# Adding up the adaLN modulation in the first section instead of the third mixer of a hybrid decoder block

## The chip, the cores and the metric

The kernel runs on 8 cores of one Trainium2 chip. Each core computes the output rows of its own 128 of the 1024 tokens. The metric is the device time in microseconds (us) of the slowest core. PE is TensorE, DVE VectorE, ACT ScalarE, POOL GpSimd, and SP the engine whose queue issues most DMAs.

## The reference

One layer of a conditioned decoder trunk. Six modulation vectors come from the conditioning vector c. The first two shift and scale the normalised input; the last four (a gate for the mixers, shift, scale and gate for the FFN) are used only at the end.

```python
c_act = jax.nn.silu(c)
mod = (c_act @ ada_w[l] + ada_b[l])[:, None, :]
sh_mix, sc_mix, gt_mix, sh_ffn, sc_ffn, gt_ffn = jnp.split(mod, 6, axis=-1)
h = rmsnorm(x, norm_mix[l]) * (1.0 + sc_mix) + sh_mix
x = x + gt_mix * hybrid_mixer(h, w_in[l], ...)
h = rmsnorm(x, norm_ffn[l]) * (1.0 + sc_ffn) + sh_ffn
x = x + gt_ffn * swiglu(h, w_ffn_up[l], w_ffn_down[l])
```

hybrid_mixer projects h with w_in and runs three causal mixers beside each other: GLA (4 heads), mLSTM (4 heads) and gated DeltaNet (8 heads, a short convolution, and per chunk of 64 tokens the inverse of a 64x64 lower triangular matrix). Their outputs are gated, summed and projected with w_out.

## The kernel before

The program has three sections with a barrier of all engines between them: the first (0 to about 484 us) holds the prologue, GLA (kind 0) and mLSTM (kind 1); the second (to 1002) the gated DeltaNet, called the third mixer here; the third w_out and the FFN. Products in full precision are made as three matmuls of a high and a low part (`hi`, `lo`).

**Section 1.** The order of work is a list, `plan`, written out by hand (L258 to L345): every engine walks the same list and does its part of each item, PE in `pe_part`, DVE in `dve_part`. The keys of each kind come in two groups (g 0 and 1) of eight steps, s 0 to 7; steps 0 to 6 build the state of the tokens before the core's own. In such a key step PE makes the key product (L398, 24 matmuls); DVE weights it into kw_f (L683 for the mLSTM), adds it to k_acc (L688, L690) and, after ACT's copy kw_hi, subtracts to kw_lo (L692); POOL makes ht_lo (L787). PE then waits for kw_lo and adds the outer product to the state (L469, item `outer`). PE's item after key step s is the outer product of step s - 1. Between the steps stand parts of the own tokens' heads (own0, own0x, own1, own2: L727 to L767 on DVE) and weight units of the own tokens (L404), whose 1 MB each SP loads in `stream_sp` (L841) in the order of their use, each when its slot is free.

**Section 2.** A greedy planner, `interleave` (L1256), orders it when the program is built. Its strands are the recurrence, the linear systems, `ends`, the convolution, the projection, and `modulation`, each a list of items with engines, assumed durations and due items; in every turn the planner takes the item that can begin first, by its own clocks, corrected by the table WEIGHT (L1237 and the lines ahead of it). All engines walk the resulting `d_plan`. The projection's items `d_proj` are pieces of PE work (L1333, three matmuls each over a range of k). For head h, `d_a` makes the products of the keys (PE L1358, DVE a_t L1567); `d_blk` sends the 16x16 diagonal blocks of a_t through DRAM to POOL (SP L1733, POOL L1667), which inverts them in 30 small steps (L1677, L1680), and sends the result back (POOL L1681); `d_inv` fetches it (SP L1740) and transposes it on DVE (xm, L1572); `d_p` with v = 0 is PE's first product with it (L1388), `d_q` the next, and so on by levels 16, 32, 64. I call the way from a_t to L1572 a leg. The recurrence has eight steps per head (L1413, L1418, L1426 on PE; d_rhs L1627 and state_d L1645 on DVE).

**The sums.** The last four modulation vectors are added up as c_act @ ada_w on DVE: 4 x 1024 columns in 8 pieces of 512, each the sum over 8 row blocks. Each of the 64 items `d_mod` takes one block of 128x512 (256 KB) in a slot `mod_raw` (two slots), multiplied by a column of c_act: the first of eight writes `mod_acc` (L1639), the others add to it (L1641). After the eighth, `d_store` stores mod_acc to DRAM (SP L1748); the next first one waits until that store has landed. SP loads each block when its slot is free (L1713). The planner spreads the 64 over section 2.

## Time and profile before

| | us |
|---|---|
| median of three runs | 1157.98 (1151.65 to 1212.48) |
| the profiled execution | 1155.54 |
| its span, core 4 (the slowest) | 1153.8 |
| spans of the other cores | 1140.6 to 1151.9 |
| section 1, section 2, section 3 in the span | 0 to 484, 484 to 1002, 1002 to 1153.8 |

The profile is of one execution on its slowest core. "Busy" adds up the instructions of an engine; the number in brackets behind an instruction of a timeline is the idle time of its engine before it, with the instruction or DMA that ended it. Matmul ends are modelled, so matmuls that run one after another overlap in the records; the distance of two starts is the time of one.

### The profile page before, as it was taken

The page shows a single profiled execution, that of the slowest core. Times are in us where ns is not written, and L with a number is a line of the kernel's source. Part 1 is how long each engine was busy: PE and PEld are TensorE (multiplying, and loading weights), DVE is VectorE, ACT ScalarE, POOL GpSimd, SP SyncE. Part 2 cuts the span into 40 slices and gives each one's busy share as a digit, 9 for nine tenths or more (in the row PEclk, how much of TensorE's full clock was granted, in tenths as well). Part 3 has the DMA queues.
Part 4 walks back from the last instruction along what each step waited for, and adds up shares of the span by engine and source line. Part 5 has one row for each costly group of instructions (what it writes and reads, how often), then busy time and mean ns, then how long its engine had stood idle before and what let it go on. Part 6 is the DMA issues. An engine that isn't in the chain of part 4 may idle for free. (4 is left out here: it accounts for less than half of the span.)

```text
span 1153.8 us, 16289 instructions; the slowest of 8 cores (1140.6 to 1153.8 us)
## 1 busy us (share of the span) xinstructions
PE 1022.7 (89%) x6129; PEld 868.1 (75%) x6129; DVE 537.3 (47%) x886; ACT 439.2 (38%) x849; POOL 276.0 (24%) x374
## 2 busy tenths in 40 slices
PE   6879999998999999589979978998988889689997
PEld 2356898997999998467768767887877877468885
DVE  0382533325652352346366746574757644242333
ACT  2242533323423222137555455554556421012223
POOL 1001222212212210032525152425243230002222
PEclk9888999999999999879889897899898855589999
DMA  9841213224134355143233123231211139198970
GB/s 275 253 133 37 74 37 110 73 74 146 38 110 147 110 176 153 46 119 101 71 90 92 61 63 83 58 109 47 81 48 44 33 96 322 53 311 258 307 238 19
DMA packets 138434, 135.43 MB, mean 117 GB/s; under 512 B 27234, under 2 KB 119906, under 8 KB 138099
## 3 DMA queue, kind: packets, MB, share of 16 engines
q1 hardware_dynamic: 137844, 133.34, 38.4%
q0 software_dynamic: 512, 1.05, 0.3%
q8 instruction: 49, 0.80, 0.3%
q14 instruction: 29, 0.24, 0.1%
HBM read 130.70 MB, written 3.67 MB: 116 GB/s over the span
## 5 line engine op out<-in xcount | busy, mean ns | idle before, releaser
L1333 PE MATMUL bank<-hT_hi,dw_hi 128*128 128x512 f32 (+1 forms) x320 | 132.2, 413 | 16.7 <-POOL dw_lo L1658 15.8
L404 PE MATMUL bank<-raw,own_t 128*128 128x256 f32 x576 | 133.4, 386 | 1.3 <-DVE own_sq L776 1.3
L1333 PE MATMUL bank<-hT_lo,dw_hi 128*128 128x512 f32 (+1 forms) x320 | 123.1, 385 | 0.0
L404 PEld LDWEIGHTS bank<-raw,own_t 128*128 128x128 f32 x576 | 110.1, 194 | 17.0 <-issue 1.6
L1333 PE MATMUL bank<-hT_hi,dw_lo 128*128 128x512 f32 (+1 forms) x320 | 122.8, 384 | 0.0
L787 POOL TENSOR_TENSOR ht_lo<-h_rows,ht_hi 128x1024 fp32r<-128x1024 f32 x28 | 68.2, 2435 | 219.4 <-ACT ht_hi L564 219.4
L1658 POOL TENSOR_TENSOR dw_lo<-dw_raw,dw_hi 128x1024 fp32r<-128x1024 f32 x24 | 61.5, 2563 | 147.4 <-ACT dw_hi L1442 147.1
L1876 PE MATMUL bank<-t_raw,aT 128*128 128x256 f32 x416 | 96.2, 386 | 0.0
L1876 PEld LDWEIGHTS bank<-t_raw,aT 128*128 128x128 f32 x416 | 80.1, 195 | 13.4 <-issue 2.4
L1333 PEld LDWEIGHTS bank<-hT_hi,dw_hi 128*128 128x128 f32 x320 | 64.1, 200 | 26.7 <-POOL dw_lo L1658 16.5
L398 PE MATMUL bank<-w_hi,hT_hi 128*128 128x256 f32 x256 | 76.2, 298 | 0.0
L1333 PEld LDWEIGHTS bank<-hT_hi,dw_lo 128*128 128x128 f32 x320 | 64.0, 200 | 12.0
L398 PE MATMUL bank<-w_lo,hT_hi 128*128 128x256 f32 x256 | 72.4, 283 | 0.0
L398 PE MATMUL bank<-w_hi,hT_lo 128*128 128x256 f32 x256 | 72.3, 283 | 0.0
L1333 PEld LDWEIGHTS bank<-hT_lo,dw_hi 128*128 128x128 f32 x320 | 64.4, 201 | 7.9
L2037 POOL TENSOR_TENSOR tw_lo<-t_raw,tw_hi 128x1024 fp32r<-128x1024 f32 x11 | 27.2, 2477 | 179.7 <-ACT tw_hi L1945 179.7
L469 PE MATMUL bank<-kw_hi,ht_hi 128*128 128x256 f32 x224 | 66.5, 297 | 2.1 <-DVE kw_lo L692 2.1
L469 PE MATMUL bank<-kw_lo,ht_hi 128*128 128x256 f32 x224 | 63.4, 283 | 0.0
L469 PE MATMUL bank<-kw_hi,ht_lo 128*128 128x256 f32 x224 | 63.3, 283 | 0.0
L398 PEld LDWEIGHTS bank<-w_hi,hT_hi 128*128 128x128 f32 x256 | 48.9, 191 | 5.3 <-issue 4.3
L1535 DVE SCALAR_TENSOR_TENSOR k_f<-conv_in,conv_w,k_f 128x1024 f32<-128x1024 f32 x24 | 44.3, 1848 | 11.1 <-ACT k_f L1467 10.3
L398 PEld LDWEIGHTS bank<-w_hi,hT_lo 128*128 128x128 f32 x256 | 48.9, 191 | 0.3
(364 smaller groups left out, 2071.1 us busy)
## 6 DMA issues: line engine op xcount, KB each, us to landing
raw<-w_in SPq DMA_DIRECT2D x40, 1024.0 KB, 6.1
t_raw<-w_ffn_up SPq DMA_DIRECT2D x22, 1024.0 KB, 11.6
mod_raw<-ada_w SPq DMA_DIRECT2D x64, 256.0 KB, 3.0
dw_raw<-w_in SPq DMA_DIRECT2D x24, 512.0 KB, 4.7
...
```

The source lines that it names most:

```text
L398: mm = nc.tensor.matmul(bank, hT[hp][:, k, tile * P:tile * P + P], W[wp][:, k], start=(k == 0 and n == 0), stop=(k == KT - 1 and n == 2))
L404: mm = nc.tensor.matmul(bank, own_t[:, k], RAW[raw_slot[u]][:, k], start=(k == 0), stop=(k == KT - 1))
L469: last = mm(banks[4 + d // 2][:, d % 2 * UW:d % 2 * UW + UW], ht[m % 2][hp][:, d * P:d * P + P], kw[m % 2][wp][:], start=(s == 0 and d % 2 ...
L787: step(pool.tensor_tensor(ht[m % 2][1][:], h_rows[:, OWN - 1 - a["s"]], ht[m % 2][0][:].bitcast(F32), ALU.subtract), "ht_lo")
L1333: last = mm(banks[n % 2][:, 0:w], dw[i % SLOTS][wp][:, k], hT[hp][:, k, c0:c0 + w], start=(k == 0 and p == 0), stop=(k == KT - 1 and p == 2))
L1535: step(stt(to, src, conv_w[:, n, ch:ch + 1], to, ALU.mult, ALU.add), "d_conv" if n == GDN_TAPS - 1 else None)
L1658: step(pool.tensor_tensor(dw[i % SLOTS][1][:], dw_raw[i % RAWS][:], dw[i % SLOTS][0][:].bitcast(F32), ALU.subtract), "dw_lo")
L1876: last = nc.tensor.matmul(banks[n % 2][:, 0:UW], aT[:, k], t_raw_of(u)[:, k], start=(k == 0), stop=(k == KT - 1))
L2037: step(pool.tensor_tensor(w[1][:, 0:4], raw[:, 0:4], w[0][:, 0:4].bitcast(F32), ALU.subtract), "t_lo_pool")
```

## The change

The 64 sums leave the planner's strands and become items `mod` of section 1's plan. They are spread evenly over the key steps that come after the last gating item: three of the second GLA group (s4 to s6), seven of the mLSTM's first group and seven of its second, three or four to a step, directly behind the key step on every engine's list. There are four slots of mod_raw in space that the gating rows have left, and mod_acc is a tile of section 1. SP's stream is sorted by the plan position at which each load's slot comes free, so loads and stores of the sums stand between the unit loads. SP waits for all eight stores at the end of section 1. Section 2's planner runs without the strand, with the same WEIGHT table.

```diff
@@ tiles
+    mod_acc = sb("mod_acc", [P, 512])
...
+    MOD_SLOTS, N_MOD = 4, 8 * KT
+    mod_raw = sb("mod_raw", [P, MOD_SLOTS, 512], at=gate_rows_at)
@@ the plan of section 1
+    steps = [n for n, (op, a) in enumerate(plan) if op == "key" and a["s"] < PAST]
+    gated = max(n for n, (op, a) in enumerate(plan) if op == "gating")
+    steps = [n for n in steps if n > gated]
+    mods, more = [("mod", dict(i=i)) for i in range(N_MOD)], {}
+    for n, at in enumerate(steps):
+        more[at] = mods[N_MOD * n // len(steps):N_MOD * (n + 1) // len(steps)]
+    plan = [x for n, item in enumerate(plan) for x in [item] + more.get(n, [])]
+    past_done = max(n for n, (op, a) in enumerate(plan) if op == "outer")
@@ def dve_part(dve, step, op, a):
+        elif op == "mod":
+            i = a["i"]
+            n, k = divmod(i, KT)
+            raw, c = mod_raw[:, i % MOD_SLOTS], c_act[:, k:k + 1]
+            dve.wait_ge(sem(f"mod_in{i % MOD_SLOTS}"), 16 * (i // MOD_SLOTS + 1))
+            if k == 0:
+                if n:
+                    dve.wait_ge(sem("mod_out"), 16 * n)
+                step(dve.tensor_scalar(mod_acc[:], raw, c, None, ALU.mult), "mod_acc")
+            else:
+                step(dve.scalar_tensor_tensor(mod_acc[:], raw, c, mod_acc[:], ALU.mult, ALU.add), "mod_acc")
@@ SP, section 1
+    def load_mod(sp, i):
+        n, k = divmod(i, KT)
+        if i >= MOD_SLOTS:
+            sp.wait_ge(sem("mod_acc"), i - MOD_SLOTS + 1)
+        else:
+            sp.wait_ge(sem("ml_c"), 1)
+        sp.dma_start(mod_raw[:, i % MOD_SLOTS], ada_w[k * P:k * P + P, 2 * D + n * 512:2 * D + n * 512 + 512]) \
+            .then_inc(sem(f"mod_in{i % MOD_SLOTS}"), 16)
+
+    def store_mod(sp, n):
+        sp.wait_ge(sem("mod_acc"), KT * (n + 1))
+        sp.dma_start(mod_dram[:, n // 2, n % 2 * 512:n % 2 * 512 + 512], mod_acc[:]).then_inc(sem("mod_out"), 16)
+
     def stream_sp(sp):
...
         for u in range(3, len(unit_src)):
-            load_unit(sp, u)
+            stream.append((last_at[raw_before[u]] if raw_before[u] is not None else past_done, load_unit, u))
+        for i in range(N_MOD):
+            stream.append((mod_at[i - MOD_SLOTS] if i >= MOD_SLOTS else gated, load_mod, i))
+            if i % KT == KT - 1:
+                stream.append((mod_at[i], store_mod, i // KT))
...
+        for _, load, i in sorted(ordered, key=lambda x: x[0]):
+            load(sp, i)
+        sp.wait_ge(sem("mod_out"), 16 * 8)
@@ section 2
-    MOD_SLOTS = 2
-    mod_raw = sb("mod_raw", [P, MOD_SLOTS, 512])
...
-    def modulation():
-        for i in range(N_MOD):
-            yield "d_mod", dict(i=i), [(DVE_, 0.65)], []
-            if i % KT == KT - 1:
-                yield "d_store", dict(i=i // KT), [(SP_, 0.3)], []
...
-                ready[n] = t + (LOAD if name in ("d_mod", "d_store") else 0)
+                ready[n] = t
...
     d_plan = [("d_split", dict(i=0))] + interleave(
         [parity(recurrence, 0), parity(recurrence, 1), parity(system, 0), parity(system, 1), every(ends),
-         every(convolution), every(projection), list(modulation())])
+         every(convolution), every(projection)])

```

DVE in section 1, from the first key step of the mLSTM's first group (kw_f, k_acc, kw_lo) to the second; sc is a part of own1. Before:

```order
L683 TENSOR_TENSOR kw_f<-bank,w_ml 128x256
L688 COPY k_acc<-kw_f 128x256
L692 TENSOR_TENSOR kw_lo<-kw_f,kw_hi 128x256
L748 TENSOR_TENSOR dq<-dq,q_t 128x128
L749 TENSOR_TENSOR qd<-qd,q_t 128x128
L754 TENSOR_TENSOR kt_sub<-kt_sub,k_t 128x4x64
L754 TENSOR_TENSOR kt_sub<-kt_sub,k_t 128x512
L683 TENSOR_TENSOR kw_f<-bank,w_ml 128x256
L690 TENSOR_TENSOR k_acc<-k_acc,kw_f 128x256
L692 TENSOR_TENSOR kw_lo<-kw_f,kw_hi 128x256
L760 TENSOR_TENSOR sc<-bank,tri 128x128
```

After:

```order
L695 TENSOR_TENSOR kw_f<-bank,w_ml 128x256
L700 COPY k_acc<-kw_f 128x256
L704 TENSOR_TENSOR kw_lo<-kw_f,kw_hi 128x256
L740 SCALAR_TENSOR_TENSOR mod_acc<-mod_raw,c_act,mod_acc 128x512 x4
L771 TENSOR_TENSOR dq<-dq,q_t 128x128
L772 TENSOR_TENSOR qd<-qd,q_t 128x128
L777 TENSOR_TENSOR kt_sub<-kt_sub,k_t 128x4x64
L777 TENSOR_TENSOR kt_sub<-kt_sub,k_t 128x512
L695 TENSOR_TENSOR kw_f<-bank,w_ml 128x256
L702 TENSOR_TENSOR k_acc<-k_acc,kw_f 128x256
L704 TENSOR_TENSOR kw_lo<-kw_f,kw_hi 128x256
L740 SCALAR_TENSOR_TENSOR mod_acc<-mod_raw,c_act,mod_acc 128x512
```

and it goes on with the first sum of the next piece, one more sum, and sc:

```order
L738 TENSOR_SCALAR mod_acc<-mod_raw,c_act 128x512
L740 SCALAR_TENSOR_TENSOR mod_acc<-mod_raw,c_act,mod_acc 128x512
L783 TENSOR_TENSOR sc<-bank,tri 128x128
L752 TENSOR_SCALAR la_t<-bank,b_g2c 128x128
L754 TENSOR_TENSOR la_t<-la_t,z_t 128x128
```

Four sums stand behind the first step's kw_lo and three behind the second's, of which the second (L738) is the first of a new piece, behind the eighth of the piece before.

DVE in section 2, around the transpose of head 2's inverse (STREAM_TRANSPOSE of 128x1024); the rows of gc, gex and g_row are the gates of a later head. Before:

```order
L1535 SCALAR_TENSOR_TENSOR v_f<-conv_in,conv_w,v_f 128x1024 x3
L1627 SCALAR_TENSOR_TENSOR d_rhs<-bank,gc,v_beta 128x128
L1641 SCALAR_TENSOR_TENSOR mod_acc<-mod_raw,c_act,mod_acc 128x512
L1572 STREAM_TRANSPOSE xm<-xmt 128x1024
L1641 SCALAR_TENSOR_TENSOR mod_acc<-mod_raw,c_act,mod_acc 128x512
L1545 COPY gc<-gdn_g 128x8
L1546 SCALAR_TENSOR_TENSOR gc<-lnss,gdn_g 128x8
```

After:

```order
L1582 SCALAR_TENSOR_TENSOR v_f<-conv_in,conv_w,v_f 128x1024 x3
L1674 SCALAR_TENSOR_TENSOR d_rhs<-bank,gc,v_beta 128x128
L1592 COPY gc<-gdn_g 128x8
L1593 SCALAR_TENSOR_TENSOR gc<-lnss,gdn_g 128x8
L1594 SCALAR_TENSOR_TENSOR gex<-lnss,gdn_g 128x8
L1595 TENSOR_TENSOR g_row<-gex,gdn_g 128x8
L1596 SCALAR_TENSOR_TENSOR g_row<-lnss,gdn_g 128x1
L1597 TENSOR_SCALAR g_row<-g_row 128x1
L1598 TENSOR_TENSOR gex<-gdn_g,gc 128x8
L1599 COPY gex<-gdn_g 128x8
L1601 SCALAR_TENSOR_TENSOR gc<-gex,gc 128x8
L1619 STREAM_TRANSPOSE xm<-xmt 128x1024
```

The sums are gone, and the gates of the later head have moved ahead of the transpose.

PE in section 2, ahead of the first product with that inverse (xm, a_t, 128x64); L1333 and L1380 are the projection. Before:

```order
L1333 MATMUL bank<-hT_lo,dw_hi 128x512
L1333 MATMUL bank<-hT_hi,dw_lo 128x512
L1418 MATMUL bank<-d_rhs,xmt 128x128
L1333 MATMUL bank<-hT_hi,dw_hi 128x512
L1333 MATMUL bank<-hT_lo,dw_hi 128x512
L1333 MATMUL bank<-hT_hi,dw_lo 128x512
L1333 MATMUL bank<-hT_hi,dw_hi 128x512
L1333 MATMUL bank<-hT_lo,dw_hi 128x512
L1333 MATMUL bank<-hT_hi,dw_lo 128x512
L1426 MATMUL bank<-v_new,k_end 128x128
L1388 MATMUL bank<-xm,a_t 128x64 x8
```

After, ahead of four narrow pieces (128x132) and that product:

```order
L1460 MATMUL bank<-state_d,k_f 128x128
L1465 MATMUL bank<-d_rhs,xmt 128x128
L1420 MATMUL bank<-q_f,k_f 128x128
L1421 MATMUL bank<-ident,g_row 128x128
L1473 MATMUL bank<-v_new,k_end 128x128
L1460 MATMUL bank<-state_d,k_f 128x128
L1389 MATMUL bank<-ones,a_t 128x1 x8
L1390 MATMUL bank<-ones,q_sq 128x1
L1465 MATMUL bank<-d_rhs,xmt 128x128
L1397 MATMUL bank<-ident,g_row 128x128 x8
L1473 MATMUL bank<-v_new,k_end 128x128
```

Where projection pieces stood, there are now steps of the recurrence and the gate products of the later head.

## Rows read from the trace of the kernel before

**Rows 1.** The page, part 1: busy us (share of the span) x instructions.

```profile
PE 1022.7 (89%) x6129; PEld 868.1 (75%) x6129; DVE 537.3 (47%) x886; ACT 439.2 (38%) x849; POOL 276.0 (24%) x374
```

**Rows 2.** Busy time by stretch of core 4, from the span's start.

```profile
core 4: us, PE busy (x) PEld busy (x) DVE busy (x) ACT busy (x) POOL busy (x), PEclk, DMA share, GB/s
275.70:345.00 69.30, 65.99 (x497) 62.07 (x495) 44.50 (x74) 27.48 (x59) 18.30 (x7) 1.00 0.24 76
364.80:422.20 57.40, 57.40 (x400) 54.58 (x399) 23.93 (x42) 15.39 (x32) 15.53 (x7) 1.00 0.41 126
...
549.00:916.50 367.50, 323.47 (x2301) 281.30 (x2302) 222.47 (x384) 198.78 (x382) 133.69 (x263) 0.91 0.25 68
916.50:1002.00 85.50, 69.31 (x397) 56.51 (x396) 35.37 (x81) 17.09 (x58) 10.42 (x34) 0.50 0.45 145
```

**Rows 3.** Waits of PE, 549.0 to 916.5 us.

```profile
engine line waited for: us in total, times, longest us
PE bank L1388 <- DVE xm L1572: 25.1, 6, 7.9
PE bank L1413 <- DVE state_d L1645: 4.2, 3, 2.4
PE bank L1369 <- DVE a_t L1567: 4.0, 1, 4.0
```

**Rows 4.** Timeline of DVE at three places of the third mixer.

```profile
start us, us, engine line op out<-in xcount [idle before <-releaser]
...
545.96 2.50 DVE L1639 TENSOR_SCALAR mod_acc<-mod_raw,c_act 128x512 f32<-128x512 f32 x1
548.50 1.42 DVE L1567 TENSOR_TENSOR a_t<-bank,a_t 128x512 f32<-128x512 f32 x2
...
677.51 0.75 DVE L1641 SCALAR_TENSOR_TENSOR mod_acc<-mod_raw,c_act,mod_acc 128x512 f32<-128x512 f32 x1
678.30 3.93 DVE L1535 SCALAR_TENSOR_TENSOR v_f<-conv_in,conv_w,v_f 128x1024 f32<-128x1024 f32 x3
...
694.36 1.25 DVE L1572 STREAM_TRANSPOSE xm<-xmt 128x1024 f32<-128x1024 f32 x1 [10.96 <-DMA xmt<-blocks]
```

**Rows 5.** The tile mod_acc: its instructions, landings, and busy time in one stretch.

```profile
engine op xcount: duration ns min/median/max, first and last start us, forms
L1641 DVE SCALAR_TENSOR_TENSOR mod_acc<-mod_raw,c_act,mod_acc x56: 750/752/1974, 496.0 to 938.9; 128x512 f32<-128x512 f32 x56
L1639 DVE TENSOR_SCALAR mod_acc<-mod_raw,c_act x8: 486/516/2500, 493.8 to 889.9; 128x512 f32<-128x512 f32 x8
...
DMA to landing us min/median/max: 2.0/2.9/14.8
...
549.00:916.50 367.50, 37.62 (x50) 0.91 0.25 68
```

**Rows 6.** Timeline of DVE in the mLSTM's first key group.

```profile
275.77 0.06 DVE L727 MEMSET cum<- 128x1 f32 x1 [9.97 <-ACT z_t L614]
...
282.12 0.43 DVE L692 TENSOR_TENSOR kw_lo<-kw_f,kw_hi 128x256 fp32r<-128x256 f32 x1 [0.28 <-ACT kw_hi L571]
284.08 0.29 DVE L748 TENSOR_TENSOR dq<-dq,q_t 128x128 f32<-128x128 f32 x1 [1.53 <-ACT kt_sub L627]
...
286.37 2.00 DVE L690 TENSOR_TENSOR k_acc<-k_acc,kw_f 128x256 f32<-128x256 f32 x1
...
290.36 0.35 DVE L729 TENSOR_SCALAR la_t<-bank,b_g2c 128x128 f32<-128x128 f32 x1 [1.21 <-ACT z_t L614]
...
302.05 0.42 DVE L690 TENSOR_TENSOR k_acc<-k_acc,kw_f 128x256 f32<-128x256 f32 x1
...
310.32 0.42 DVE L683 TENSOR_TENSOR kw_f<-bank,w_ml 128x256 f32<-128x256 f32 x1 [2.09 <-PE bank L398]
```

**Rows 7.** Waits of PE, 275.7 to 345.0 us.

```profile
PE bank L469 <- DVE kw_lo L692: 2.1, 1, 2.1
```

**Rows 8.** Timeline of POOL: ht_lo, and the inverse of head 2.

```profile
292.17 3.47 POOL L787 TENSOR_TENSOR ht_lo<-h_rows,ht_hi 128x1024 fp32r<-128x1024 f32 x1 [4.09 <-ACT ht_hi L564]
...
677.34 0.30 POOL L1680 TENSOR_TENSOR blk_x<-blk_x,blk_t 64x63 f32<-64x63 f32 x1
677.72 0.71 POOL L1677 TENSOR_TENSOR blk_t<-blk_a,blk_x 64x64 f32<-64x64 f32 x1
678.50 1.26 POOL L1680 TENSOR_TENSOR blk_x<-blk_x,blk_t 64x64 f32<-64x64 f32 x1
```

**Rows 9.** Timeline of PE: projection pieces and L1388 of heads 1 and 2.

```profile
626.80 0.39 PE L1333 MATMUL bank<-hT_hi,dw_hi 128*128 128x512 f32 x1
627.03 0.39 PE L1333 MATMUL bank<-hT_lo,dw_hi 128*128 128x512 f32 x1
...
627.95 2.00 PE L1388 MATMUL bank<-xm,a_t 128*128 128x64 f32 x16 [0.31 <-DVE xm L1572]
...
630.13 0.28 PE L1333 MATMUL bank<-hT_lo,dw_hi 128*128 128x132 f32 x1
630.24 0.27 PE L1333 MATMUL bank<-hT_hi,dw_lo 128*128 128x132 f32 x1
...
695.66 3.68 PE L1388 MATMUL bank<-xm,a_t 128*128 128x64 f32 x16 [7.88 <-DVE xm L1572]
```

More of the change, by code:

```diff
@@ L839, in load_unit @@
         sp.dma_start(RAW[raw_slot[u]][:], w_v[:, :, col:col + UW]).then_inc(sem(f"w_in{raw_slot[u]}"), 16)
-    def stream_sp(sp):
-        for u in range(3, len(unit_src)):
-            load_unit(sp, u)
+    def load_mod(sp, i):
[9 more added lines that the diff above has]
+        sp.dma_start(mod_dram[:, n // 2, n % 2 * 512:n % 2 * 512 + 512], mod_acc[:]).then_inc(sem("mod_out"), 16)
+    def stream_sp(sp):
+        last_at, mod_at = {}, {}
+        for n, (op, a) in enumerate(plan):
+            if op == "mod":
+                mod_at[a["i"]] = n
+            elif "u" in a and a["u"] in split_units:
+                if op == "split":
+                    last_at[a["u"]] = n
+            elif "u" in a:
+                last_at[a["u"]] = n
+        stream = []
+        for u in range(3, len(unit_src)):
+            stream.append((last_at[raw_before[u]] if raw_before[u] is not None else past_done, load_unit, u))
[3 more added lines that the diff above has]
+                stream.append((mod_at[i], store_mod, i // KT))
+        highest = {load_unit: 0, load_mod: 0, store_mod: 0}
+        ordered = []
+        for at, load, i in stream:
+            highest[load] = max(highest[load], at)
+            ordered.append((highest[load], load, i))
+        for _, load, i in sorted(ordered, key=lambda x: x[0]):
+            load(sp, i)
+        sp.wait_ge(sem("mod_out"), 16 * 8)
     def prologue_pe(pe):
@@ L1122, in _build @@
     a_t = sb("a_t", [P, 2, NT, P])
-    MOD_SLOTS = 2
-    mod_raw = sb("mod_raw", [P, MOD_SLOTS, 512])
-    assert here() == factor_at
-    area["at"] += D * 4
+    assert here() <= factor_at
+    area["at"] = factor_at + D * 4
     xm = sb("xm", [P, 2, NT, P])
-    mod_acc = sb("mod_acc", [P, 512])
     conv_in = sb("conv_in", [P, S + GDN_TAPS - 1])
@@ L1720, in _ @@
                 load_item(sp, i)
-            for i in range(MOD_SLOTS):
-                load_mod(sp, i)
             for op, a in d_plan:
```

26 lines of the change are left out of this document (removed).

## The prediction

> **What bounds the kernel now.** I read the parts of the profile page first, then the table of busy time by stretch, the waits of PE in two stretches, the tile of the sums, and last the timelines of DVE, POOL and PE at the places that the change touches. The page says that PE is busy for 89% of the span and DVE for 47% [rows 1], so the kernel as a whole is bound by TensorE, and a DVE instruction costs something only where PE stands waiting for what is behind it. Where that is, the table by stretch shows [rows 2]. In 275.7 to 345.0 us, the seven key steps of the mLSTM's first key group, PE is busy for 65.99 of 69.30 us at the full granted clock, but DVE already has 44.50 us of work there. In 364.8 to 422.2, the same steps of the second group, PE never waits and DVE has 23.93 us of 57.40. In 549.0 to 916.5, the heart of the third mixer, PE is busy for 323.47 of 367.50 us at a granted clock of 0.91, so it idles for 44.0 us. In 916.5 to 1002.0, its tail, the clock is 0.50.
>
> The waits of PE in the third mixer name what ends those 44.0 us [rows 3]: 25.1 are waits of L1388 for DVE's transpose of xm (L1572), six times and up to 7.9 us; the step's own a_t costs 4.0 once; the rest is many small ones, state_d with 4.2 the largest. L1388 is the first product with the inverted 16x16 blocks. DVE is named as its releaser, but DVE's timeline shows it idle for 10.96 us before the transpose at 694.36, until the DMA that brings the inverse [rows 4]: what ends last is a leg of DMA out, POOL inverse, DMA back, not a queue of DVE work. That is the first thing to hold against a gain from taking work off DVE.
>
> **The change part by part.** Mine is a sum of three terms, made against the profiled execution's own 1155.5 us; the median of the runs shown is 1157.98.
>
> **A, the sums in section 1: +12 us.** The 64 sums are 56 multiply-adds of 0.752 us and 8 multiplies of 0.516 [rows 5]. By the code they stand behind the key steps' kw_lo: 11 in the last three steps of the second GLA group, 26 in the mLSTM's first group, 27 in its second. In the stretch 275.7 to 345.0 that is 23 x 0.752 + 3 x 0.516 = 18.8 us. In its steps s1, s3 and s5 an eighth sum is followed by the next first one, which waits until the store of mod_acc has landed: 2.9 us by the median landing [rows 5], so 8 us for three, in which DVE does nothing else, since everything of the step stands behind it. DVE's need becomes 44.5 + 18.8 + 8 = 71.3 us in 69.3. So the question is which of its idle times the sums can fill. Idle time that ACT or PE ends behind the place of the sums is, from the timeline, 1.53 us in s0, 1.21 in s1, 0.6 in s2, 3.5 in s3 (with a wait of 2.09 for PE), and 3.5 to 4.9 in s4, s5 and s6; the first two and the 2.09 are shown [rows 6]. Against it stand 3.0 us (four sums), 5.0, 3.0, 5.7, 2.3, 5.0 and 3.0. Late are then 1.5 + 3.8 + 2.4 + 2.2 = 9.9 in s0 to s3, and 0 in the rest. PE is close behind DVE there: in s0 it waits 2.1 us for kw_lo already [rows 7], so I pass the 9.9 on in full. Another 2 us come from POOL: k_acc, 0.42 us where nothing is beside it, took 2.00 beside POOL's ht_lo [rows 6], and ht_lo took 3.47 at 292.17 [rows 8]; sums that read two tiles will meet ht_lo in each step. In the second group 27 sums are 20 us, which DVE's 33 idle us hold; in the GLA steps 11 sums meet DVE idle times such as the 9.97 us before 275.77 [rows 6]. I cost both at nothing; without that cover they would be late by one store wait each, 3 us. Bounds of A: +2, if the queue of PE work ahead hides all but s1, and +24, if of the 26.8 us added only the 2.09 and little else is filled. I take 12.
>
> The row on k_acc is where a rule bears on it. The Trainium skill, "SBUF — State Buffer", section "Who interferes with whom", says that a DVE instruction with two SBUF inputs contends with a GpSimd instruction that reads SBUF, and that the later of the two is blocked outright. k_acc at 2.00 against 0.42 agrees. By that rule each of seven steps could lose up to ht_lo's 2.4 us, 17 us in all, in place of my 2.
>
> SP's part of A: the loads and stores of the sums now stand in SP's queue ahead of the unit loads, and SP waits for sums there. The unit loads wait for slots long before PE needs them, so I cost it at nothing; if that cover went, one late load of a unit would be a PE wait of a few us. The last wait for the eighth store is at the section's end, by then long landed.
>
> **B, relief of section 2 with the order as it was: -10 us.** 50 of the 64 sums stand in 549.0 to 916.5, 37.6 [rows 5] of DVE's 222.5 us. The direct gain is the sum at 545.96, 2.50 us long, right ahead of the a_t for which PE waited 4.0 [rows 3, 4]: -2.5. In front of the transposes no sum decides anything, DVE being idle there. But a sum stretches the leg itself: a POOL step of the inverse took 0.71 us beside a sum at 677.5, where its like took 0.30, and 1.26 beside a convolution [rows 4, 8]. With some two sums beside an inverse I take 0.9 us for each of six legs: -5. The small waits, 44.0 - 25.1 - 4.0 = 15 us, fall with DVE's load by 17%: -2.5. Bounds: 0, if every wait ends on the legs, and -22, half of the 44.0. I take the sum of the three.
>
> **C, the section's new order: +10 us.** The planner no longer sees the sums and places everything anew. It is the projection that covers the legs: a piece is three matmuls that start 0.23 us apart [rows 9], 0.69 us. Counted in PE's order from a head's own product (L1358, whose copy is a_t) to its L1388, heads 0 to 7 have 32, 31, 21, 23, 27, 25, 16 and 0 whole pieces before, and 32, 27, 7, 24, 20, 12, 13 and 0 after, with four narrow ones in head 2 and eight in head 5. That is 40 whole pieces less, 28 us of cover; a narrow one, whose matmuls start 0.12 us apart [rows 9], is 0.36. In heads 2 and 5 narrow pieces and the next head's gate products stand in for some 4 to 5 us. By head that lengthens the stalls by 2 us (head 1), 6 (2), 5 (4), 4 (5) and 2 (6), less 0.5 in head 3: 18.5. The pieces are not lost: they now stand where PE has its 15 us of small waits, and I give back a good third of these, 5.5. The tail begins with 47 of 64 recurrence steps done where it was 41; its 85.5 us [rows 2] are mostly the last head's own chain, so -3. Bounds: +26, if nearly all of the 28 us becomes idle time, and -8, if the stalls don't grow and the tail loses six steps at over a us each. I take 10, near the middle: no row shows a leg with so little beside it, and the nearest is the stall of 7.88 with 21 pieces [rows 9].
>
> Sum: 1155.5 + 12 - 10 + 10 = 1167.5 us, 0.8% above the median.
>
> **The rivals.** *R1, faster: DVE did pace section 2.* For it: 44.0 us of idle PE, nearly all with a DVE releaser, and a clock of 0.91 in the stretch that would rise. Against it: the 10.96 us that DVE idles before the transpose. Price: half of the 44.0 goes (-22), the clock goes from 0.91 to 0.95 of 323 us of matmuls (-13), A is 12: 1132 us. It decides if the legs, not only the small waits, shorten by over 2 us each.
>
> *R2, slower: DVE becomes the pace of the seven key steps.* Place: 275.7 to 345.0. The demand is 71.3 us, with 5 of POOL's blocking 76, and idle times that hang on DVE's own chain through ACT stay, some 14 of its 24.8: 90 us where there are 69.3, A = +21. Then PE has gaps in each step, and matmuls slow: after its stall of 7.88 L1388's sixteen took 3.68 us, after one of 0.31 they took 2.00 [rows 9]; at a clock of 0.95 in place of 1.00, 66 us of matmuls cost 3 more. With C at 16, since the legs have the same inverse and less beside it, and B at -10, this is 1155.5 + 24 - 10 + 16 = 1185.5 us. It decides from the point where DVE is late by more than PE's queue ahead in s1 and again in s3, so that the s5 store wait adds too.
>
> *R3, both are hidden.* A sinks to +4, because PE can take own units while kw_lo is late; B and C cancel: about 1157 us. For it: PE waits only 3.3 us in the stretch now. Against it: PE's queue is in order, and nothing else stands ahead of L469.
>
> **How the numbers follow.** Forecast 0.41, R1 0.13, R2 0.24, R3 0.22. A measurement of this kernel tells about 2% from no change, here below 1134.8 or above 1181.1 us. Forecast and R3 lie within: 0.63; R1 is faster: 0.13; R2 slower: 0.24. The forecast's own range, with A from 7 to 17 and C from 4 to 17, is about 1156 to 1180. The range that holds 8 in 10 runs down past R3 and part of the way to R1, and up past R2: 1138 to 1191.
>
> **What would show it.** In the changed profile the stretch of the mLSTM's first key group should be 79 to 84 us long, with DVE waits for the store (2 to 3 us, three times) and PE waits for kw_lo at s0 to s3; if it stays under 73, A is wrong. L1388's waits should sum to 35 to 47 us, most of it in heads 2, 4 and 5; if they sum to 25 or less, C is wrong, and if that comes with inverse legs shorter by 2 us or more, R1 is right. POOL's inverse steps should show fewer of 0.7 us. A second key group that grows by over 3 us, or a unit load that PE waits for, would make my zeros wrong.

## The result and the profile after

The changed kernel is slower: 1192.68 us in its profiled execution, a median of 1218.85 over five (1192.68 to 1280.75), beside 1171.3 for the kernel before in its five (1151.65 to 1212.48). The ratio of undisturbed executions is 1.0305, interval 1.0226 to 1.0383. Both medians also take in executions in which the cores of one die ran at a lower clock, and the ratio leaves these out. The forecast was 1167.5 with a range to 1191 and slower at 0.24.

The page of the changed kernel, part 1, beside [rows 1]:

```profile
PE 1043.3 (88%) x6129; PEld 881.6 (74%) x6129; DVE 535.9 (45%) x886; ACT 439.4 (37%) x849; POOL 260.0 (22%) x374
```

DVE has as much work as before, PE has 20.6 us more. To see where the time went I split the program at fixed pieces of PE's work, on all eight cores, and took the median of the cores: the first group runs from the start of GLA's last outer product (s6 of its second group) to that of s6 of the mLSTM's first group, the second from there to s6 of the mLSTM's second, section 2 from the first projection matmul to the first product of section 3. The expectations below call that last one the first FFN product; it is the first of w_out.

| us, median of eight cores | mLSTM first group | second group | section 2 |
|---|---|---|---|
| before | 89.7 | 84.7 | 511.7 |
| changed | 106.3 | 89.4 | 528.7 |

Behind the first outer product of GLA the rest differs by less than half a us (143.5 and 143.7 for the GLA groups, 65.2 both from the second group to section 2, 145.8 and 145.4 from the first product of section 3 to the end). What lies ahead of GLA, which the change does not touch, took 106.1 and 104.7, with single cores at 102.7 to 108.6 in both. So 21.3 us came in section 1 and 17.0 in section 2.

**Section 1.** Busy time by stretch on the slowest core (273.4 to 358.4 holds the same 497 matmuls as 275.7 to 345.0 in [rows 2]; 564 to 955, like its 549.0 to 916.5, runs from the first a_t to the last):

```profile
core 3: us, PE busy (x) PEld busy (x) DVE busy (x) ACT busy (x) POOL busy (x), PEclk, DMA share, GB/s
273.40:358.40 85.00, 75.42 (x497) 69.52 (x495) 65.14 (x100) 27.52 (x59) 18.81 (x7) 0.88 0.49 150
564.00:955.00 391.00, 348.13 (x2382) 301.56 (x2383) 192.61 (x350) 203.25 (x394) 120.23 (x264) 0.86 0.11 26
```

The seven key steps take 85.0 us in place of 69.3, with DVE at 65.14 and the clock at 0.88. What PE waits for there, and in 376 to 450, the second group:

```profile
engine line waited for: us in total, times, longest us
PE bank L533 <- DVE kt_sub L777: 5.9, 2, 3.5
PE bank L481 <- DVE kw_lo L704: 2.1, 1, 2.1
```

```profile
PE bank L544 <- DVE sc L783: 3.4, 1, 3.4
```

[rows 7] named kw_lo with 2.1, and it still is 2.1. The new waits are not for kw_lo. They are for kt_sub and sc, the parts of the own heads that stand behind the sums on DVE. DVE's timeline in the first group shows how:

```profile
start us, us, engine line op out<-in xcount [idle before <-releaser]
279.86 0.42 DVE L704 TENSOR_TENSOR kw_lo<-kw_f,kw_hi 128x256 fp32r<-128x256 f32 x1 [0.28 <-ACT kw_hi L583]
280.32 3.12 DVE L740 SCALAR_TENSOR_TENSOR mod_acc<-mod_raw,c_act,mod_acc 128x512 f32<-128x512 f32 x4
283.47 2.34 DVE L771 TENSOR_TENSOR dq<-dq,q_t 128x128 f32<-128x128 f32 x1
...
288.86 0.75 DVE L740 SCALAR_TENSOR_TENSOR mod_acc<-mod_raw,c_act,mod_acc 128x512 f32<-128x512 f32 x1
292.07 0.48 DVE L738 TENSOR_SCALAR mod_acc<-mod_raw,c_act 128x512 f32<-128x512 f32 x1 [2.46 <-DMA mod_scratch<-mod_acc]
...
300.94 5.13 DVE L740 SCALAR_TENSOR_TENSOR mod_acc<-mod_raw,c_act,mod_acc 128x512 f32<-128x512 f32 x4
...
314.46 0.49 DVE L738 TENSOR_SCALAR mod_acc<-mod_raw,c_act 128x512 f32<-128x512 f32 x1 [2.96 <-DMA mod_scratch<-mod_acc]
...
339.39 0.49 DVE L738 TENSOR_SCALAR mod_acc<-mod_raw,c_act 128x512 f32<-128x512 f32 x1 [3.15 <-DMA mod_scratch<-mod_acc]
```

The four sums end at 283.44, and dq, behind them, takes 2.34 us where it took 0.29 [rows 6]: it now meets POOL's ht_lo, which runs from 282.95. In the kernel before, dq waited 1.53 us for ACT and was through before. At 300.94 it is four sums themselves that meet the next ht_lo, which runs from 303.13: they take 5.13 us in place of 3.12, ahead of the second kt_sub. In s1, s3 and s5 the next first sum waits 2.46, 2.96 and 3.15 us for the store. And PE, waiting for kt_sub, comes out of both stalls at half clock:

```profile
287.38 2.32 PE L533 MATMUL bank<-dq,kt_sub 128*16 128x16 f32 x16 [2.41 <-DVE kt_sub L777]
...
291.45 0.41 PE L410 MATMUL bank<-w_lo,hT_hi 128*128 128x256 f32 x1
291.66 0.41 PE L410 MATMUL bank<-w_hi,hT_hi 128*128 128x256 f32 x1
...
308.48 2.33 PE L533 MATMUL bank<-dq,kt_sub 128*16 128x16 f32 x16 [3.51 <-DVE kt_sub L777]
```

L533 takes 2.32 us for its sixteen matmuls (1.42 before), and the key product's starts lie 0.21 us apart; at the full clock of the kernel before they lay 0.12.

**Section 2.** PE's waits for L1388's line (now L1435) and for the three links of the recurrence (L1460, L1465, L1473; L1413, L1418 and L1426 before), from the first a_t to the last. Changed, 564 to 955 us:

```profile
PE bank L1435 <- DVE xm L1619: 10.1, 4, 4.7
PE bank L1460 <- DVE state_d L1680: 9.8, 8, 3.0
PE bank L1460 <- DVE state_d L1671: 4.3, 2, 3.2
PE bank L1473 <- ACT v_new L1562: 1.8, 4, 0.5
PE bank L1465 <- DVE d_rhs L1674: 1.7, 3, 0.8
```

Before, beside the 25.1 and 4.2 of [rows 3]:

```profile
PE bank L1426 <- ACT v_new L1515: 2.0, 1, 2.0
PE bank L1413 <- DVE state_d L1624: 1.9, 4, 0.8
PE bank L1418 <- DVE d_rhs L1627: 1.6, 2, 0.8
```

The waits of L1388's line fell from 25.1 to 10.1 (from 25.8 to 13.5 in the whole of section 2). What rose are the links of the recurrence, from 9.7 to 17.6. They rose in the tail behind the last a_t as well (from 11.2 to 20.0 by the same lines), but the tail is no longer for it: to the first product of w_out it took 91.9 us before and 90.0 now (medians of the cores). PE's idle time in the stretch is much as before, 42.9 us where it was 44.0. But the clock is 0.86, where it was 0.91. A stretch with recurrence steps shows what that means:

```profile
780.00:796.00 16.00, 14.05 (x91) 12.28 (x88) 4.83 (x12) 7.25 (x17) 7.03 (x25) 0.50 0.18 43
```

```profile
778.88 0.76 PE L1460 MATMUL bank<-state_d,k_f 128*128 128x128 f32 x2 [2.37 <-DVE state_d L1680]
...
790.06 0.80 PE L1460 MATMUL bank<-state_d,k_f 128*128 128x128 f32 x2 [1.10 <-DVE state_d L1671]
```

In 780 to 796 PE is busy for 14.05 of 16 us, but at 0.50, the lower of the two levels; the waits before and in it are no longer than 2.37 and 1.10.

### The profile page after: what moved, and what is told of

Same layout as the page of the kernel before. It is cut to its first block and busy times, and to the rows that moved or that the text cites. A ratio compares the mean times of both kernels' runs of the same rounds, so it can differ in the third digit from the quotient of the medians.

```text
span 1190.9 us, 16291 instructions; the slowest of 8 cores (1178.3 to 1190.9 us)
## 1 busy us (share of the span) xinstructions
PE 1043.3 (88%) x6129; PEld 881.6 (74%) x6129; DVE 535.9 (45%) x886; ACT 439.4 (37%) x849; POOL 260.0 (22%) x374
## 5 line engine op out<-in xcount | busy, mean ns | idle before, releaser
L1380 PE MATMUL bank<-hT_hi,dw_hi 128*128 128x512 f32 (+1 forms) x320 | 134.4, 420 | 18.6 <-POOL dw_lo L1693 18.6
L1380 PE MATMUL bank<-hT_hi,dw_lo 128*128 128x512 f32 (+1 forms) x320 | 125.7, 393 | 0.0
L1380 PE MATMUL bank<-hT_lo,dw_hi 128*128 128x512 f32 (+1 forms) x320 | 125.4, 392 | 0.0
L1693 POOL TENSOR_TENSOR dw_lo<-dw_raw,dw_hi 128x1024 fp32r<-128x1024 f32 x24 | 59.1, 2465 | 194.6 <-ACT dw_hi L1489 194.3
L1895 PEld LDWEIGHTS bank<-t_raw,aT 128*128 128x128 f32 x416 | 80.3, 195 | 13.5 <-issue 2.5
L1380 PEld LDWEIGHTS bank<-hT_hi,dw_hi 128*128 128x128 f32 x320 | 65.7, 205 | 28.6 <-POOL dw_lo L1693 19.5
L1380 PEld LDWEIGHTS bank<-hT_hi,dw_lo 128*128 128x128 f32 x320 | 65.2, 204 | 12.4
L1380 PEld LDWEIGHTS bank<-hT_lo,dw_hi 128*128 128x128 f32 x320 | 65.8, 206 | 8.3
L1562 ACT ACTIVATE v_new<-bank 128x128 f32<-128x128 f32 x64 | 17.8, 278 | 127.7 <-PE bank L1465 126.8
L1582 DVE SCALAR_TENSOR_TENSOR k_f<-conv_in,conv_w,k_f 128x1024 f32<-128x1024 f32 x24 | 43.3, 1803 | 30.1 <-ACT k_f L1514 29.4
## 6 DMA issues: line engine op xcount, KB each, us to landing
t_raw<-w_out SPq DMA_DIRECT2D x4, 1024.0 KB, 13.1
```

The lines of the kernel that those rows point to most:

```text
L1380: last = mm(banks[n % 2][:, 0:w], dw[i % SLOTS][wp][:, k], hT[hp][:, k, c0:c0 + w], start=(k == 0 and p == 0), stop=(k == KT - 1 and p == 2))
L1562: step(A(v_new[:, h % 2], REC_BANK[h % 2][:, P:2 * P], ACT.Copy), side("v_new", h))
L1582: step(stt(to, src, conv_w[:, n, ch:ch + 1], to, ALU.mult, ALU.add), "d_conv" if n == GDN_TAPS - 1 else None)
L1693: step(pool.tensor_tensor(dw[i % SLOTS][1][:], dw_raw[i % RAWS][:], dw[i % SLOTS][0][:].bitcast(F32), ALU.subtract), "dw_lo")
L1895: last = nc.tensor.matmul(banks[n % 2][:, 0:UW], aT[:, k], t_raw_of(u)[:, k], start=(k == 0), stop=(k == KT - 1))
```

## The experiments

The medians of the eight cores, for all runs (in us; "to section 2" is the stretch between the second group and section 2):

| | first group | second | to section 2 | section 2 | ratio to before |
|---|---|---|---|---|---|
| before | 89.7 | 84.7 | 65.2 | 511.7 | |
| changed | 106.3 | 89.4 | 65.2 | 528.7 | 1.0305 (1.0226 to 1.0383) |
| old order kept | 106.8 | 89.9 | 65.7 | 487.1 | none |
| the same again | 106.4 | 88.7 | 66.5 | 487.9 | none |
| few sums | 89.7 | 85.2 | 65.2 | 526.7 | 1.0118 (1.0062 to 1.0173) |
| two buffers | 98.0 | 90.6 | 66.1 | 532.2 | 1.0355 (1.026 to 1.045) |
| stalls filled | 107.4 | 89.4 | 65.6 | 528.0 | none |
| other weights | 106.7 | 89.5 | 65.2 | 499.6 | 1.0103 (1.0033 to 1.0172) |
| sums in gaps | 99.8 | 93.4 | 78.7 | 486.9 | 1.0092 (1.0044 to 1.014) |
| sums by four | 89.7 | 84.9 | 68.9 | 486.2 | 0.9791 (0.9768 to 0.9813) |
| one input | 89.7 | 84.7 | 65.3 | 509.9 | none |
| no loads | 89.7 | 84.7 | 65.2 | 502.3 | none |
| narrow sums | 89.7 | 84.7 | 65.1 | 503.2 | 1.0032 (0.9949 to 1.0116) |

"None" stands where the executions gave no interval. The stretches of a run are those of its profiled execution. Single cores lie up to some 7 us from such a median of section 2 in most runs, and up to 14 in one, so a difference under some 4 us between two medians is not read.

### Old order kept

```diff
+    LOAD = 4.0
+    def modulation():
...
-         every(convolution), every(projection)])
+         every(convolution), every(projection), list(modulation())])
+    d_plan = [x for x in d_plan if x[0] not in ("d_mod", "d_store")]
```

> The sums stay in section 1 as in the changed kernel, but section 2 is planned with the sums' strand in it, and the sums' items are then taken out of the finished list: PE's order in section 2 is that of the kernel before. Theory 1 (the new order costs the 19 us of section 2, by stalls that let the granted clock fall to half): from the first projection to the first FFN product it takes about 505 to 515 us, where the kernel before took 514.8 and the changed one 534.1; the whole is 20 to 28 us below the changed kernel's, a ratio to the kernel before of 1.000 to 1.015. Rival (the lack of the sums costs, whatever the order, because DVE's convolutions then stand elsewhere beside POOL's inverse): section 2 stays within 5 us of 534, ratio 1.025 to 1.035.

Section 2 took 487.1 us, below what theory 1 gave. So the sums' leaving is worth 24.6 us in the old order, and the new order costs 41.6 on top (528.7 - 487.1). PE's waits from the first a_t to the last (564 to 909 us, slowest core), and the busy time of that stretch:

```profile
PE bank L1444 <- DVE xm L1628: 9.9, 4, 4.5
PE bank L1469 <- DVE state_d L1689: 3.4, 2, 2.4
PE bank L1482 <- ACT v_new L1571: 2.0, 1, 2.0
PE bank L1474 <- DVE d_rhs L1683: 1.2, 3, 0.8
PE bank L1469 <- DVE state_d L1680: 0.2, 1, 0.2
```

```profile
564.00:909.00 345.00, 320.78 (x2302) 280.00 (x2303) 188.08 (x333) 199.96 (x384) 121.77 (x264) 0.91 0.13 29
```

Against the changed kernel L1388's line (here L1444) waits the same, 9.9 beside 10.1, and the recurrence's three lines (L1469, L1474, L1482) 6.8 in place of 17.6. From first to last a_t it takes 345 us in place of 391, with PE busy for 320.78 at 0.91 in place of 348.13 at 0.86. In full-clock time that is 292 and 299 (the product of the two); the 7 more are work that the new order puts ahead of the tail, 77 matmuls, of which 36 are recurrence steps and 41 narrow products of the inverses. Of the 46 us, then, 18.7 are idle time (42.9 against 24.2; 10.8 of it in the recurrence's lines), 7 moved work, and the other 20 matmuls that ran at a lower clock. That is an account of busy time; that a full clock alone would give the 20 back does not follow from it. The medians of the eight cores say the same:

| us, first a_t to last | length | PE idle | clock | recurrence's waits | last a_t to w_out |
|---|---|---|---|---|---|
| before | 364.1 | 41.0 | 0.90 | 8.5 | 91.9 |
| changed | 386.2 | 44.1 | 0.88 | 19.3 | 90.0 |
| old order kept | 343.3 | 28.5 | 0.93 | 6.8 | 91.2 |
| the same again | 344.0 | 29.2 | 0.93 | 7.3 | 90.7 |
| other weights | 357.2 | 28.4 | 0.91 | 12.5 | 90.1 |

The new order's whole cost lies ahead of the last a_t, and the work moved out of the tail makes the tail only 1.2 us shorter.

No interval came of the whole time. The fastest executions took 1167.06 and 1168.22 us, beside 1169.01 and 1170.98 of the kernel before on that chip.

### The same again

> The run with the old order kept in section 2, once more, for an interval. By the stretches of its first profile (section 1 +20 us, section 2 -24 against the kernel before) the whole is within 8 us of the kernel before: ratio 0.993 to 1.003. If the changed kernel's 3% were not mainly the order, it would be above 1.015.

Section 2 gave 487.9. The fastest execution took 1150.46, the kernel before's 1152.83. Both runs are in line with "within 8 us", and neither proves it to a per cent.

### Few sums

```diff
-    MOD_SLOTS, N_MOD = 4, 8 * KT
+    MOD_SLOTS, N_MOD = 4, 8
...
-            n, k = divmod(i, KT)
+            n, k = i, 0
```

> 56 of the 64 sums and their loads are left out (each of the eight pieces is the first product alone, so the modulation is not the full sum); the rest is the changed kernel, with its order of section 2. Theory 1: section 1 falls back by 18 to 22 us to that of the kernel before, section 2 stays at 534: ratio 1.010 to 1.022. Rival (section 2 is slow because of what section 1 leaves behind): both fall back, ratio 0.995 to 1.005. Second rival (the sums' place costs little in itself, the loads' traffic beside the unit loads costs): can't be told from theory 1 here, since loads go too.

Theory 1: section 1 falls back to 89.7 and 85.2, section 2 stays at 526.7. What 56 of the 64 sums do to section 1 has no part in section 2's loss.

### Two buffers

```diff
-    mod_acc = sb("mod_acc", [P, 512])
+    mod_acc = sb("mod_acc", [P, 2, 512])
...
-                if n:
-                    dve.wait_ge(sem("mod_out"), 16 * n)
+                if n >= 2:
+                    dve.wait_ge(sem("mod_out"), 16 * (n - 1))
```

> mod_acc gets two buffers, so the first sum of a piece no longer waits for the store of the piece before; nothing else. Theory A1 (the store waits of 2.5 to 3.2 us in s1, s3 and s5 are what turns the sums into PE stalls, of 2.4 and 3.5 us, each followed by some 12 us at half clock): the mLSTM's first key group, 15.8 us longer in the changed kernel, loses 10 to 15 us of that; whole 10 to 15 us below the changed kernel, ratio 1.015 to 1.025. Rival A2 (the 26 sums fill DVE whatever they wait for): the group stays 10 us or more too long, ratio 1.025 to 1.035.

Between the two: the first group fell by 8.3 us, half of its 16.6. By the medians of the cores s3, from the outer product before it to its own, fell from 18.5 us to 15.0 (12.1 before), and s4 to s6 went back to their old lengths. But s1 stayed at 15.7 (10.2 before), though DVE no longer waits there:

```profile
297.18 2.34 DVE L771 TENSOR_TENSOR dq<-dq,q_t 128x128 f32<-128x128 f32 x1
...
302.57 0.75 DVE L740 SCALAR_TENSOR_TENSOR mod_acc<-mod_raw,c_act,mod_acc 128x512 f32<-128x512 f32 x1
303.36 0.49 DVE L738 TENSOR_SCALAR mod_acc<-mod_raw,c_act 128x512 f32<-128x512 f32 x1
```

dq takes 2.34 again, and the four sums ahead of s3's kt_sub again take 5.24 in place of 3.12 beside an ht_lo (core 0). The 8.3 us that are left are s1 and s3, the two steps in which DVE meets ht_lo; no run took that meeting alone away. In s1, as I read it, the stall for kt_sub came first, and the half-clock matmuls behind it were slow enough to hide the store wait. (In the changed kernel these run to 294.2 behind the first stall and to 318.4 behind the second, some 7 and 10 us, not the 12 of the expectation.) The whole did not become faster by a measurable amount.

### Stalls filled

```diff
         elif op == "own1":
+            if kind == 0 and f < 2:
+                pe.wait_ge(sem("state_in"), 4)
+                for m in range(24):
+                    mm(banks[2][:, 0:UW], hT[0][:, 0, 0:P], hT[0][:, 0, 0:UW], start=True, stop=True)
```

> The changed kernel with 24 matmuls that nobody reads, 128x256, some 2.8 us at full clock, put in front of the score product of GLA heads 0 and 1, where PE waited 2.4 and 3.5 us. Theory C1 (the larger part of a stall's price is the half clock behind it): the two stalls shrink below 1 us, the granted clock of the mLSTM's first key group rises from 0.87 to 0.95 or more, and the whole falls by 5 to 10 us below the changed kernel. Rival C2 (the stall's own length is its price): no change, within 2 us, or slower by up to 3.

C1's mechanism and C2's result. On core 4, 275 to 357 us:

```profile
275.00:357.00 82.00, 71.25 (x512) 65.79 (x512) 62.02 (x92) 25.69 (x56) 17.23 (x6) 0.98 0.46 145
```

```profile
PE bank L548 <- ACT e_r L609: 3.8, 2, 2.4
...
PE bank L537 <- DVE kt_sub L781: 1.2, 1, 1.2
```

```profile
310.92 0.49 DVE L742 TENSOR_SCALAR mod_acc<-mod_raw,c_act 128x512 f32<-128x512 f32 x1 [4.10 <-DMA mod_scratch<-mod_acc]
...
312.64 0.28 ACT L628 ACTIVATE q_t<-bank 128x128 f32<-128x128 f32 x1 [7.92 <-DVE sc L787]
```

The clock is 0.98, the waits for kt_sub (here L537) fell from 5.9 to 1.2, and the first group is as long as before the edit, 107.4 us. In place of two long stalls there are several of at most 2.4. The longest names ACT's e_r, but ACT had stood 7.92 us until DVE's sc, and sc stands behind a first sum that waited 4.10 us for the store; all the other waits there name DVE. So in these steps the half clock costs nothing of its own: PE's slow matmuls hide DVE's lateness, and full-speed ones uncover it. DVE is the pace, as rival R2 had it.

### Other weights

```diff
-    WEIGHT = {"d_p": -0.1, "d_inv": 1.2, "d_blk": 1.2, "d_split": -1.4, ...
+    WEIGHT = {"d_p": -0.1, "d_inv": -0.1, "d_blk": 1.3, "d_split": -3.2, ...
```

> The changed kernel with another table of weights for the planner, chosen so that without the sums its order again has 24 or more whole projection pieces in the legs of heads 1 to 5 (27, 24, 24, 30, 24, then 16 in head 6, against 27, 7, 24, 20, 12, 13 in the changed kernel) and no recurrence step of a head directly behind the one before it ahead of the last head's product (7 such places in the changed kernel). Section 1 as in the changed kernel. Theory C (too little cover in two legs and recurrence steps in bunches make the 43 us between the two orders): section 2 takes 485 to 505 us, where the changed kernel has 534 and the order kept 491; ratio to the kernel before 0.99 to 1.01. Rival (something else of the old order, such as when the convolutions meet POOL's inverse, or how many steps are done ahead of the tail): section 2 stays above 515.

499.6: with an order that is neither the old nor the new, but has its legs covered and no bare recurrence steps, 29 of the 41 us are gone. PE's waits from the first a_t to the last, 565 to 931 us:

```profile
PE bank L1433 <- DVE xm L1617: 10.7, 3, 5.2
PE bank L1458 <- DVE state_d L1678: 6.5, 4, 2.6
PE bank L1463 <- DVE d_rhs L1672: 3.8, 3, 1.9
...
PE bank L1458 <- DVE state_d L1669: 1.4, 2, 1.2
```

The recurrence's lines (L1458, L1463) wait 11.7 us, between the 6.8 with the old order and the 17.6 of the changed kernel. PE's idle time is back at that of the old order (28.4 and 28.5, medians, in the table above), so the last 12 us are not idle time; the clock is still at 0.91 beside 0.93. Which of the two, cover or bare steps, made how much of the 41 is not told apart by this.

### Sums in gaps, and by four

Both keep the old order, have two buffers, and put the sums ahead of items for which DVE sat idle in the kernel before. The first had eight and ten at some places:

```diff
-    steps = [n for n in steps if n > gated]
...
+    for at, count in ((place("key", kind=0, g=1, s=4) + 1, 4), (place("key", kind=0, g=1, s=5) + 1, 4),
+                      (place("key", kind=0, g=1, s=6) + 1, 3), (place("gate_m", kind=0, j=3), 4),
+                      (place("own0", kind=0, f=0), 8), (place("own2", kind=0, f=3), 2),
...
```

> Section 2 in the order of the kernel before without the sums (as the run with the order kept); in section 1 no sum stands in the mLSTM's first key group: 11 stay behind the last GLA key steps, the others stand ahead of items for which DVE sat idle 3 to 13 us in the kernel before (the last GLA gate, the first own head, the key steps s0 to s2 and three gates of the mLSTM's second group, and own0x of its third head), with two buffers of mod_acc. Theory (DVE paced the first group's steps; it has room elsewhere): the first group's seven outer products span 88 to 92 us (before 89.6, changed 105.3), the second's 84 to 90 (84.7, 90.3), section 2 takes 485 to 500; the whole is 15 to 25 us below the kernel before, a ratio of 0.975 to 0.990. Rival 1 (49 us of DVE work and 16 MB of loads cost some 20 us in section 1 wherever they stand, since bursts wait for their loads): ratio 0.995 to 1.005.

A miss, and not by the rival's whole reason either: steps s1 to s6 were back near their old lengths, but at three of the four places with more than four sums DVE stood still for 14 to 17 us (at the fourth, with six, for 4.3). DVE and SP at the first:

```profile
267.80 1.54 DVE L749 SCALAR_TENSOR_TENSOR mod_acc<-mod_raw,c_act,mod_acc 128x512 f32<-128x512 f32 x2
285.04 3.11 DVE L749 SCALAR_TENSOR_TENSOR mod_acc<-mod_raw,c_act,mod_acc 128x512 f32<-128x512 f32 x4 [15.70 <-DMA mod_raw<-ada_w]
```

```profile
259.24 15.77 SPq L871 DMA_DIRECT2D raw<-w_in  x4
275.06 0.58 SPq L884 DMA_DIRECT2D mod_scratch<-mod_acc  x1
275.68 12.82 SPq L879 DMA_DIRECT2D mod_raw<-ada_w  x8
```

Four sums had their blocks; the next four waited 15.70 us, since SP sent their loads only at 275.68, behind a store and four unit loads at which it had waited for slots from 259.24 on. So the second version has at most four at a place, in 18 places:

```diff
-                      (place("own0", kind=0, f=0), 8), (place("own2", kind=0, f=3), 2),
+                      (place("own0", kind=0, f=0), 4), (place("own2", kind=0, f=3), 3),
...
+                      (place("gate_m", kind=2, j=1), 4), (place("gate_m", kind=2, j=2), 3)):
```

> As the run with the sums in DVE's idle times, but never more than four sums at one place, as many as there are slots, so that each place finds its blocks loaded; the places run from the last GLA key steps to the gates at the end of section 1, none of them in the steps s0 to s6 of the mLSTM's first group. Theory (the three stalls of 8 to 12 us of that run came from second fours whose loads were sent only after the first four and stood behind unit loads): no DVE wait for a block above 4 us, the first group's outer products span 88 to 94 us, the second's 84 to 92, section 1 is at most 6 us longer than in the kernel before, section 2 takes 488 to 502; the whole is 12 to 24 us below the kernel before, a ratio of 0.980 to 0.990. Rival (the loads themselves, 16 MB beside the unit loads, make units late): waits of PE for raw blocks of some us each, ratio 0.995 or more.

0.9791: faster than the kernel before, by 2.1%, with the two mLSTM groups at 89.7 and 84.9 and section 2 at 486.2.

DVE still sat idle for blocks, as the view of the tile mod_acc on core 0 says (us, times):

```profile
  DMA mod_raw<-ada_w: 18.4, 7
```

That is 18.4 us in seven places; single waits came to 8.4 us on core 3, so the bound of 4 us in the expectation did not hold. The first group does not feel it; the stretch to section 2 is 3.7 us longer.

### What the sums cost in section 2

Three runs took the kernel before, in its own order, and left out one part of the sums each.

```diff
-                step(stt(mod_acc[:], raw, c, mod_acc[:], ALU.mult, ALU.add), "mod_acc")
+                step(ts(mod_acc[:], raw, c, None, ALU.mult), "mod_acc")
```

> The kernel before, with the 56 multiply-adds of the sums replaced by multiplies of the loaded block alone (so the sums are not added up: the modulation is that of the last block of each piece), at the same places; one SBUF tile is read in place of two, 0.5 us in place of 0.75. Theory B1 (the sums slow POOL's inverse because both read SBUF through what DVE's second input takes): POOL's eight inverses, 12.4 us on the average before and 10.6 without any sums, come to 11.2 or less, and L1388's waits fall from 25.8 to 15 to 20 us. Rival B2 (it is the sums' time on DVE and their loads, not the second input): the inverses stay at 12 or more, L1388's waits within 3 us of 25.8.

```diff
-            dve.wait_ge(sem(f"mod_in{i % MOD_SLOTS}"), 16 * (i // MOD_SLOTS + 1))
+            dve.wait_ge(sem(f"mod_in{i % MOD_SLOTS}"), 16)
...
-                elif op == "d_mod" and MOD_SLOTS <= a["i"] + MOD_SLOTS - 1 < N_MOD:
-                    sp.wait_ge(sem("mod_acc"), a["i"])
-                    load_mod(sp, a["i"] + MOD_SLOTS - 1)
```

> The kernel before, its order and its 64 sums on DVE unchanged, but only the first two of the 64 blocks are loaded (the sums work on those two again and again, so the modulation is wrong by all other blocks). Of the 24 to 28 us that section 2 gains when the sums leave it in the old order, this tells the loads' part. Theory L (the loads of 256 KB delay the small transfers of the inverse's legs: the read of the blocks took 3.7 us before and 2.6 without sums and loads): the read falls to 2.6, section 2 from 514 to 500 to 508. Rival D (DVE's time and what it displaces is the price): section 2 within 4 us of 514.

```diff
-                step(ts(mod_acc[:], raw, c, None, ALU.mult), "mod_acc")
+                w = 512 if n == 0 else 8
+                step(ts(mod_acc[:, 0:w], raw[:, 0:w], c, None, ALU.mult), "mod_acc")
...
-                step(stt(mod_acc[:], raw, c, mod_acc[:], ALU.mult, ALU.add), "mod_acc")
+                step(stt(mod_acc[:, 0:8], raw[:, 0:8], c, mod_acc[:, 0:8], ALU.mult, ALU.add), "mod_acc")
```

> The kernel before, its order and its 64 loads unchanged, but each sum after the first piece's first takes 8 of 512 columns (the rest of the modulation is left out), so that a sum holds DVE for some 0.1 us in place of 0.75. Theory D (DVE's time is the price): POOL's inverses fall from 12.4 to under 11, section 2 from 514 to 488 to 498. Rival L (the loads): section 2 stays above 505.

A narrow sum still held DVE for 0.23 us, not 0.1:

```profile
L1642 DVE SCALAR_TENSOR_TENSOR mod_acc<-mod_raw,c_act,mod_acc x56: 225/227/1719, 488.7 to 915.3; 128x8 f32<-128x8 f32 x56
```

Section 2 took 509.9, 502.3 and 503.2 us, beside 511.7 with all and 487.5 with none. The second input alone is not the price (1.8 us, not told from none); but taking it out does not end the meeting with POOL, as a POOL step (L1680) beside a sum takes 0.55 us in the kernel before, 0.36 in that run, and 0.27 beside a narrow sum, as it does with DVE idle (means over the cores). Loads and DVE's time each give about 9, together 17.9 of the 24.2 that go with the sums: theory L held in its time, though the read came to 2.8 us and not 2.6; theory D (488 to 498) and its rival (above 505) both missed the 503.2. The other 6.3 us are not accounted for. The legs, from a_t to the transpose, on the slowest core, mean of eight (out: until POOL asks for the blocks; read: until it has them; back: from the inverse to the transpose):

| us | out | read | POOL inverse | back | leg |
|---|---|---|---|---|---|
| before | 5.8 | 3.7 | 12.4 | 7.6 | 29.5 |
| one input | 5.8 | 3.9 | 11.6 | 8.8 | 30.1 |
| no loads | 5.8 | 2.8 | 11.6 | 8.6 | 28.8 |
| narrow sums | 5.8 | 3.8 | 11.4 | 8.1 | 29.0 |
| old order kept | 5.7 | 2.6 | 10.6 | 8.4 | 27.3 |
| changed | 5.4 | 2.6 | 10.7 | 8.2 | 26.9 |

Without loads POOL reads its blocks in 2.8 us in place of 3.7; the inverse comes to 10.6 only when the sums are gone altogether. On the same cores, in the kernel before, a convolution (v_f) stands beside the inverses of heads 0, 2, 4 and 5, which take 12.7 to 14.4 us (a step of 0.30 us took 1.26 there, [rows 8]), and the other four take 11.2 on the mean; with the sums gone and the old order kept, a convolution stands beside head 2's alone, at 13.1, and the others take 10.3. So the sums' own price on an inverse is 0.9 us, and a convolution beside it, in three heads more than without sums, some 2 us on top.

## Why the prediction was wrong

By its own sum: 1155.5 + 12 - 10 + 10. The runs give 1155.5 + 21.3 - 24.2 + 41.2, with the mean of the two runs in the old order, 487.5, for section 2: 1193.8, where 1192.68 was measured.

- **C, the new order, is the step that failed**, in its mechanism and its size: +41 where I had 10 and a bound of 26. I counted the projection pieces in the legs, took each missing one as a longer stall at L1388, and gave "a good third" of PE's small waits back to the moved pieces. L1388's waits did not grow to the 35 to 47 us that I had named; they fell to 13.5. By the prediction's own test that makes C wrong. I had treated recurrence steps as filling, like pieces. A step is a chain of its own through ACT and DVE, and where pieces no longer stand between its links, the links wait: 17.6 us ahead of the last a_t, 6.8 with the old order. No such wait is over 3.2 us, but the granted clock is 0.86 in place of 0.91, and by busy time 20 of the 46 us are matmuls that ran slower. I priced C without any clock term. The tail, for which I took off 3, gave 1.9 against the kernel before and 1.2 against the old order.
- **B, the relief**, -24 where I had -10 and a bound of -22. Its direction and the place were right: the legs shortened by 2.2 us on the mean with the old order (2.6 in the changed kernel), POOL's inverses from 12.4 to 10.6 us. I put 0.9 on a leg, for sums beside the inverse alone, which is what they cost there, and had not counted that the loads delay the small transfers and that the sums move convolutions beside the inverse. R1's condition, legs shorter by over 2 us, was thus met. Its time was not, as the order took more than that back.
- **A, the sums in section 1**, +21.3 where I had 12 and a bound of 24. The stretch of the seven key steps is 85.0 us, just above the 79 to 84 that I had named, and the three store waits are there at 2.46 to 3.15, 8.6 in all for my 8. But the waits of PE were for kt_sub and sc, not for kw_lo: I had followed the key step's own product and not the own heads' parts, which are next in DVE's queue. And the second group, costed at nothing, took 4.7: four sums ahead of sc in s6 kept PE for 3.4 us.
- **The rule on SBUF.** The Trainium skill, "SBUF — State Buffer", "Who interferes with whom", calls the ports that DVE and GpSimd share an exclusive lock, for which the one that issues later waits. dq at 2.34 us behind the sums, in place of 0.29, agrees: ht_lo had begun 0.52 us ahead of it and ended at 285.66, dq at 285.81. In the seven steps the sums brought two such meetings, dq's and that of four sums (5.13 us in place of 3.12), some 4 us in all, where I had 2 and a loss in each step would have been 17.
- **R2** had the side and the place of section 1 right, DVE as the pace of those steps, at +24 for the 21.3 measured. Its time, 1185.5, is near by luck in part: it had 16 for C, from stalls in the legs, where the order cost 41, and -10 for B, where the relief gave 24.
- SP's queue cost next to nothing, as I had it, in the changed kernel (one unit load, 0.7 us); in the run with the gaps the same queue cost three stalls.

The 3% is thus the sum of a gain and two losses, all larger than forecast. Shown by runs are the three terms, that section 2's loss goes with the old order, and that section 1's goes when the sums are few or stand elsewhere. Argued only is the split of C into idle time and clock, which is read from busy shares; a fill like that of section 1 was not tried in section 2.
